# An expert block in a transformer layer: the gated half finished first, and the block's sums as one-pass products of gated rows

**Profile.** One profiled execution on the slowest core, in us unless ns is written; L12 is line 12 of the kernel. 1 busy time (PEld: TensorE's weight loads), 2 busy tenths in 40 slices (PEclk: granted clock), 3 DMA queues, 4 the chain that ended last, 5 costly groups with the idle time before them and its releaser, 6 DMA issues.

```text
span 1287.2 us, 15187 instructions
## 1 busy us (share of the span) xinstructions
PE 1207.2 (94%) x5850; PEld 536.9 (42%) x5851; DVE 372.5 (29%) x737; ACT 185.8 (14%) x360; POOL 59.2 (5%) x89
## 2 busy tenths in 40 slices
PE   5899999889999999999999999999999999999996
PEld 1888655453343433333333333333443333333342
DVE  1944364631321112222111111122211122211114
ACT  2200264110111001110010000011110011101001
POOL 2230053000000000000000000000000000000000
PEclk9899999979999999999999999999999999999998
DMA  9973488309499999999999999999699999999590
GB/s 372 369 208 131 160 258 318 130 27 383 184 415 429 430 428 429 427 429 430 428 429 427 429 430 428 429 428 403 256 416 429 429 427 429 428 428 429 238 391 33
DMA packets 49044, 454.40 MB, mean 353 GB/s; under 512 B 16736, under 2 KB 16776, under 8 KB 20320
## 3 DMA queue, kind: packets, MB, share of 16 engines
q1 hardware_dynamic: 48064, 450.90, 84.7%
q0 software_dynamic: 512, 1.72, 0.4%
q10 hardware_dynamic: 448, 1.50, 0.4%
HBM read 453.06 MB, written 1.05 MB: 353 GB/s over the span
## 4 chain that ended last, share of the span: by engine, by line
PE 52%; DMA 39%; DVE 4%; issue 2%; ACT 1%; SPq 0%; POOL 0%; DVEq 0%; POOLq 0%
DMA ring<-in_moe_w_up 37%; PE pair L1201 23%; PE pair L1248 9%; PE pair L1010 9%; PE pair L1091 2%; DMA ring<-in_ada_w 2%; PE pair L1187 1%; PE pair L1026 1%; PE pair L968 1%; DVE hT_mem L899 1%; PE pair L1036 1%; PE pair L1049 1%; DVE v_mem L905 1%; DVE v_mem L906 1%; PE pair L1135 1%
## 5 line engine op out<-in xcount | busy, mean ns | idle before, releaser
L1201 PE MATMUL pair<-ring,v_mem 128*64 128x512 f32 x2240 | 495.8, 594 | 29.6 <-DMA ring<-in_moe_w_up 29.2
L1201 PEld LDWEIGHTS pair<-ring,v_mem 128*64 128x64 f32 x2240 | 181.1, 137 | 336.0 <-issue 274.5
L1248 PE MATMUL pair<-ring,v_mem 128*64 128x512 f32 x1120 | 248.1, 595 | 1.5
L905 DVE TENSOR_SCALAR v_mem<-pair 128x512 f32<-128x512 f32 x35 | 24.2, 692 | 719.8 <-PE pair L1211 719.8
L1248 PEld LDWEIGHTS pair<-ring,v_mem 128*64 128x64 f32 x1120 | 92.5, 137 | 132.9 <-issue 132.7
L579 ACT ACTIVATE v_mem<-v_mem 128x512 f32<-128x512 f32 x35 | 22.1, 630 | 538.8 <-DVE v_mem L905 538.8
L899 DVE TENSOR_TENSOR hT_mem<-hT_mem,pair 128x512 f32<-128x512 f32 x140 | 89.4, 680 | 8.0 <-PE pair L1187 8.0
L1187 PE MATMUL pair<-v_mem 64*128 64x512 f32 x280 | 78.8, 641 | 3.4 <-ACT v_mem L591 0.8
L1127 PE MATMUL pair<-q_mem,pT_mem 128*64 128x512 f32 x288 | 71.5, 618 | 1.3 <-DVE pT_mem L848 1.3
L379 POOL TENSOR_TENSOR rstd<-ms,neghalf 128x1 f32<-128x1 f32 (+1 forms) x8 | 4.7, 594 | 1071.7 <-DVE ms L627 1071.7
L591 ACT ACTIVATE v_mem<-pair 128x512 f32<-128x512 f32 x35 | 20.9, 597 | 228.7 <-PE pair L1248 228.7
(11 more groups left out here) (217 smaller groups left out, 944.5 us busy)
## 6 DMA issues: line engine op xcount, KB each, us to landing
ring<-in_moe_w_up SPq DMA_DIRECT2D x128, 2048.0 KB, 23.2
ring<-in_moe_w_down SPq DMA_DIRECT2D x64, 2048.0 KB, 20.3
ring<-in_ada_w SPq DMA_DIRECT2D x24, 1024.0 KB, 8.4
ring<-in_na_w_qkv SPq DMA_DIRECT2D x12, 1024.0 KB, 27.4
ring<-in_na_w_o SPq DMA_DIRECT2D x4, 1024.0 KB, 15.1
tokens<-in_na_rpb SPq DMA_DIRECT2D x32, 96.0 KB, 6.4
gain<-in_norm_g POOLq DMA_DIRECT2D x3, 512.0 KB, 5.7
tokens<-in_x SPq DMA_DIRECT2D x1, 1024.0 KB, 5.0
```

The lines of the kernel that those rows point to most:

```text
L905: d.tensor_scalar(glu, bank[0][:, :], LIMIT, None, ALU.min).then_inc(glu_ready, 1)
L1201: last = mm(bank[half][64 * n:64 * n + 64, :], xT[:, k % 4, 64 * (k // 4):64 * (k // 4) + 64], w[:, c0:c0 + HALF], start=k == 0, stop=False)
L1248: last = mm(bank[2][64 * n:64 * n + 64, :], aT[:, j, 64 * half:64 * half + 64], w[:, HALF * n:HALF * n + HALF], start=k == 0, stop=k == KC ...
```

**Starting point.**

| what | value |
|---|---|
| measured time, three runs | median 1287.46 us (1286.85 to 1291.06) |
| the profiled execution | 1288.93 us; span 1287.2 us |
| PE busy | 1207.2 us (94%) |
| DVE, ACT busy | 372.5 us (29%), 185.8 us (14%) |
| chain that ended last | PE 52%, DMA 39%, DVE 4% |
| idle of PE ahead of the up products, for the transfer | 29.2 us |
| matmul instructions of L1187 (combinations and others) | 280, 78.8 us |
| one-pass products of L1010 with 512 columns | 192, one after the other from 107.9 to 151.2 us |

**Reference program.**

```python
def moe(x, w_router, b_router, w_up, b_up, w_down, b_down):
    ...
    gates = jnp.sum(jax.nn.one_hot(top_i, N_EXPERTS, dtype=jnp.float32) * top_w[..., None], axis=1)
    out = jnp.zeros((B * L, D), jnp.float32)
    for e in range(N_EXPERTS):
        hid = xt @ w_up[e] + b_up[e]
        x_glu = jnp.minimum(hid[:, :D_EXPERT], SWIGLU_LIMIT)
        x_lin = jnp.clip(hid[:, D_EXPERT:], -SWIGLU_LIMIT, SWIGLU_LIMIT)
        act = x_glu * jax.nn.sigmoid(SWIGLU_ALPHA * x_glu) * (x_lin + 1)
        y = act @ w_down[e] + b_down[e]
        out = out + gates[:, e:e + 1] * y.astype(jnp.float32)
    return out.astype(x.dtype).reshape(B, L, D)
```

**Modification.** The last up chunk is used for the gated half first: its products and its bias, with a signal of its own, and then those of the linear half. VectorE clamps the gated half and multiplies it by its sigmoid as soon as that half is done, and multiplies by the clamped linear half last. The slot matrix comb holds ones in place of gates; two products of comb with the tokens' gates give a gate for each slot, in a further column of bank 4. ScalarE copies that column out, and scales y by it as it takes y out of PSUM, rounded to the one-pass type (y_high); VectorE makes the rest (y_low, scaled y less y_high). A combination is then four one-pass products of combT with y_high and y_low, accumulated in the same banks, in place of two full float32 ones.

```diff
--- before.py
+++ after.py
@@ -81,6 +81,7 @@
         q_mem = sb("q_mem", [P, KC * TOK])
         qT = q_mem[:, :].rearrange("p (k t) -> p k t", k=KC)
         h2 = q_mem[:, :].rearrange("p (t d) -> p t d", t=2)
+        v_round = also("v_round", [P, 4 * D])
         v_mem = sb("v_mem", [P, 4 * D])
         v = v_mem[:, :].rearrange("p (t d) -> p t d", t=4)
 
@@ -90,8 +91,9 @@
         sig = v_mem[:, 1536:2048]
         act = v_mem[:, 2048:2560]
         aT = v_mem[:, 2560:3072].rearrange("p (j s) -> p j s", j=4)
-        y = v_mem[:, 3072:3584]
-        combT = v_mem[:, 3584:3840].rearrange("p (t s) -> p t s", t=2)
+        y_high, y_low = v_round[:, 3072:3584], hT_low_mem[:, 512:1024]
+        combT = v_round[:, 3584:3840].rearrange("p (t s) -> p t s", t=2)
+        gate_tok, gate_slot = v_mem[:, 3840:3842], v_mem[:, 3842:3843]
         tmp = v_mem[:, 0:2048].rearrange("p (t d) -> p t d", t=2)
         junk = v_mem[:, 2048:3072]
         mod_high, mod = [], []
@@ -197,10 +199,10 @@
         xe_ready, xeT_done = sem("xe_ready"), sem("xeT_done")
         pick_ready, comb_ready = sem("pick_ready"), sem("comb_ready")
         gather_done, xT_ready, combT_done, combT_ready = sem("gather_done"), sem("xT_ready"), sem("combT_done"), sem("combT_ready")
-        up_done, glu_ready, lin_ready = sem("up_done"), sem("glu_ready"), sem("lin_ready")
+        glu_done, up_done, glu_ready, lin_ready = sem("glu_done"), sem("up_done"), sem("glu_ready"), sem("lin_ready")
         sig_ready, pre_ready, act_ready = sem("sig_ready"), sem("pre_ready"), sem("act_ready")
         aT_low, aT_high, aT_dve, aT_act = sem("aT_low"), sem("aT_high"), sem("aT_dve"), sem("aT_act")
-        y_ready = sem("y_ready")
+        y_ready, y_split, slot_gates = sem("y_ready"), sem("y_split"), sem("slot_gates")
         part_done, acc_done = sem("part_done"), sem("acc_done")
         gated, fin_ready = sem("gated"), sem("fin_ready")
 
@@ -582,13 +584,15 @@
                 sc.wait_ge(combT_done, b + 1)
                 if not is_first:
                     sc.wait_ge(part_done, b * 4 + 4)
+                s.activation(gate_slot, bank[4][:, TOK:TOK + 1], ACT.Copy).then_inc(slot_gates, 1)
                 s.activation(combT, bank[4][:, 0:TOK].rearrange("p (t s) -> p t s", t=2), ACT.Copy).then_inc(combT_ready, 1)
                 sc.wait_ge(aT_high, b + 1)
                 s.activation(aT[:, 2:4, :], bank[4][:, 0:TOK].rearrange("p (j s) -> p j s", j=2),
                              ACT.Copy).then_inc(aT_act, 1)
                 take_xT(b + 1)
                 sc.wait_ge(ring_free, b * PER + (EXP + PER))
-                s.activation(y, bank[2][:, :], ACT.Copy).then_inc(y_ready, 1)
+                sc.wait_ge(slot_gates, b + 1)
+                s.activation(y_high, bank[2][:, :], ACT.Copy, scale=gate_slot).then_inc(y_ready, 1)
 
             block_step(0, is_first=True)
             last_block = number_of_blocks(sc)
@@ -851,9 +855,8 @@
             def make_comb(ranks, gates, b):
 
                 for t in range(2):
-                    ins = d.tensor_scalar(comb[:, t, :, :], slot_no[:, :, :], ranks[:, t, bass.ds(b, 1)],
-                                          gates[:, t, bass.ds(b, 1)], ALU.is_equal, ALU.mult)
-                ins.then_inc(comb_ready, 1)
+                    d.tensor_scalar(comb[:, t, :, :], slot_no[:, :, :], ranks[:, t, bass.ds(b, 1)], None, ALU.is_equal)
+                d.tensor_copy(gate_tok.unsqueeze(2), gates[:, :, bass.ds(b, 1)]).then_inc(comb_ready, 1)
 
             def make_bsel(b):
 
@@ -901,24 +904,27 @@
             def block_step(b, is_first=False):
                 ve.wait_ge(gather_done, b + 1)
                 make_pick(rank_col, b + 1)
+                ve.wait_ge(glu_done, b + 1)
+                d.tensor_scalar(glu, bank[0][:, :], LIMIT, None, ALU.min).then_inc(glu_ready, 1)
+                ve.wait_ge(glu_ready, b + 1)
+                ve.wait_ge(sig_ready, b + 1)
+                d.tensor_tensor(glu, glu, sig, ALU.mult).then_inc(pre_ready, 1)
                 ve.wait_ge(up_done, b + 1)
-                d.tensor_scalar(glu, bank[0][:, :], LIMIT, None, ALU.min).then_inc(glu_ready, 1)
                 d.tensor_scalar(lin, bank[1][:, :], LIMIT, -LIMIT, ALU.min, ALU.max).then_inc(lin_ready, 1)
-                ve.wait_ge(glu_ready, b + 1)
+                ve.wait_ge(pre_ready, b + 1)
                 ve.wait_ge(lin_ready, b + 1)
-                d.scalar_tensor_tensor(act, lin, 1.0, glu, ALU.add, ALU.mult).then_inc(pre_ready, 1)
+                d.scalar_tensor_tensor(act, lin, 1.0, glu, ALU.add, ALU.mult).then_inc(act_ready, 1)
                 if not is_first:
                     ve.wait_ge(acc_done, b * 4)
                 add_part(0, b, is_first)
-                ve.wait_ge(pre_ready, b + 1)
-                ve.wait_ge(sig_ready, b + 1)
-                d.tensor_tensor(act, act, sig, ALU.mult).then_inc(act_ready, 1)
                 make_bsel(b + 1)
                 ve.wait_ge(aT_low, b + 1)
                 d.tensor_copy(aT[:, 0:2, :], bank[5][:, 0:TOK].rearrange("p (j s) -> p j s", j=2)).then_inc(aT_dve, 1)
                 add_part(1, b, is_first)
                 ve.wait_ge(combT_done, b + 1)
                 make_comb(rank_col, gate_col, b + 1)
+                ve.wait_ge(y_ready, b + 1)
+                d.scalar_tensor_tensor(y_low, bank[2][:, :], gate_slot, y_high, ALU.mult, ALU.subtract).then_inc(y_split, 1)
 
             block_step(0, is_first=True)
             last_block = number_of_blocks(ve)
@@ -1184,43 +1190,63 @@
                 if banks == (6, 7):
                     pe.wait_ge(acc_done, b * 4 + 2 * t)
                 for n in range(2):
-                    mm(bank[banks[n]][:, :], combT[64 * n:64 * n + 64, t, :], y[64 * n:64 * n + 64, :],
-                       start=True, stop=True).then_inc(part_done, 1)
+                    mm(bank[banks[n]][:, :], combT[64 * n:64 * n + 64, t, :], y_high[64 * n:64 * n + 64, :],
+                       start=True, stop=False)
+                for n in range(2):
+                    mm(bank[banks[n]][:, :], combT[64 * n:64 * n + 64, t, :], y_low[64 * n:64 * n + 64, :],
+                       start=False, stop=True).then_inc(part_done, 1)
 
             def block_step(b, e, is_first=False):
 
 
+                def up(half, k):
+
+                    w = expert_chunk(k // 2)[:, 2 * D * (k % 2):2 * D * (k % 2) + 2 * D]
+                    for n in range(2):
+                        c0 = D * half + HALF * n
+                        last = mm(bank[half][64 * n:64 * n + 64, :], xT[:, k % 4, 64 * (k // 4):64 * (k // 4) + 64],
+                                  w[:, c0:c0 + HALF], start=k == 0, stop=False)
+                    return last
+
+                def add_bias(half):
+
+                    for n in range(2):
+                        c0 = D * half + HALF * n
+                        last = mm(bank[half][64 * n:64 * n + 64, :], bsel, bup_parts[:, c0:c0 + HALF],
+                                  start=False, stop=True)
+                    return last
+
                 pe.wait_ge(xT_ready, b + 1)
-                for k in range(KC):
+                for k in range(KC - 2):
                     if k % 2 == 0:
                         expert_chunk_here(pe, e, k // 2)
-                    w = expert_chunk(k // 2)[:, 2 * D * (k % 2):2 * D * (k % 2) + 2 * D]
-                    for half in range(2):
-                        for n in range(2):
-                            c0 = D * half + HALF * n
-                            last = mm(bank[half][64 * n:64 * n + 64, :], xT[:, k % 4, 64 * (k // 4):64 * (k // 4) + 64],
-                                      w[:, c0:c0 + HALF], start=k == 0, stop=False)
+                    up(0, k)
+                    last = up(1, k)
                     if k % 2 == 1:
                         last.then_inc(ring_free, 1)
                     if is_first and k == 3:
                         make_tables()
+                expert_chunk_here(pe, e, UPS - 1)
                 pe.wait_ge(bsel_ready, b + 1)
-                for half in range(2):
-                    for n in range(2):
-                        c0 = D * half + HALF * n
-                        last = mm(bank[half][64 * n:64 * n + 64, :], bsel, bup_parts[:, c0:c0 + HALF],
-                                  start=False, stop=True)
-                last.then_inc(up_done, 1)
+                up(0, KC - 2)
+                up(0, KC - 1)
+                add_bias(0).then_inc(glu_done, 1)
+                up(1, KC - 2)
+                up(1, KC - 1).then_inc(ring_free, 1)
+                add_bias(1).then_inc(up_done, 1)
 
                 if is_first:
                     start_sums(0)
                 else:
-                    pe.wait_ge(y_ready, b)
+                    pe.wait_ge(y_split, b)
                     pe.wait_ge(combT_ready, b)
                     combine(0, b)
                 pe.wait_ge(comb_ready, b + 1)
                 for t in range(2):
```

(7 more changed lines are left out.)

**Estimate beforehand.** In the expert phase the weight transfer (29.37 us a block) or PE (27.30) sets the pace. Seven middles save 2.7 us, less 0.4 for block 0 and 0.2 at the end: 2.1 less, 1285.4 us, 8 times in 10 within 1283.0 and 1288.4.

**Outcome.** About level: a run takes 0.35% less time than it did.

The changed kernel takes 1282.93 us (median of 8 runs, 1281.87 to 1286.32), the kernel before 1287.37 us (median of 8). The ratio is 0.9965, with a 95% interval from 0.9953 to 0.9977: 4.4 us faster, with an interval from 3.0 to 6.1 us. The forecast was 1285.4 us, 8 times in 10 within 1283.0 and 1288.4.

The account below looks back on a forecast made before the run.

Parts of the forecast that it names:

- a shorter middle: Between a block's last bias product and first down product: about 6.05 us, forecast to become 0.38 us shorter.
- where the time can move: Expert phase: PE savings vanish where PE waits for weights (29.37 us a block); elsewhere PE sets a block, 27.30 us.
- the three pauses of the transfer: The weight transfer pauses only at the three experts with a second block; ordinary middles count only around these.
- A combination of four one-pass products: In the middle, twice a block: 0.63 us in place of 1.06, 0.43 saved each, 0.86 together.
- The wait of the second combination for VectorE's sums: In the middle: about 0.14 us beyond the gather, expected to go, raising the saving from 0.86 to 1.00 us.
- The gate products: In the middle: a cost of two products, four small instructions with their weight loads, estimated at 0.4 us.
- the copy of the slot gates: At the middle's last wait, put ahead of the combT copy: a cost estimated at 0.22 us.
- Block 0: The block without a combination: it was to pay 0.4 us.
- The end: The end of the kernel, where the split stands between copy and product: it was to pay 0.2 us.
- seven middles: About two ordinary middles at each of the first two pauses, three behind the last transfer-bound block: 2.7 us saved.

**Why the prediction was too small.**

The change made the kernel 4.4 us faster (1287.37 to 1282.93 us), where 2.1 us had been forecast; the time lies just outside the range, and the gain is twice what was said. The middle is TensorE's work between the last bias product and the first down product of a block. Two things make the gain by the traces: a shorter middle, which the forecast sized too small and which brings 3.1 us, and an earlier landing of the last part of the weights that TensorE waits for, which was not in the sum at all and brings the rest. The 3.1 us alone would lie just inside the interval of the measured gain (3.0 to 6.1 us), so the second thing rests on the traces and on the run with a delayed chunk below, more than on this one time.

**Right: where the time can move.** The forecast said that TensorE's savings vanish in the wait for the weights in most blocks and count only around the three pauses of the transfer. The period of a transfer-bound block stayed 29.37 us, and TensorE's wait for the weights grew from 29.2 to 41.2 us. From the landing that ends the last transfer-bound stretch to VectorE's last operation, with three middles between them, 83.09 us became 81.93, 1.16 us less: 3 x 0.55 less 0.46 for the longer end gives 1.19.

**Right in mechanism, the size off: the middle.** Forecast 0.38 us shorter, measured 0.55 (block 27.30 to 26.75). A combination of four one-pass products takes 0.66 us in place of 1.06, so 0.40 saved against 0.43 forecast. The wait of the second combination for VectorE's sums went, 0.15 against 0.14. The gate products cost 0.34 against 0.40. The step that was mis-sized is the copy of the slot gates ahead of the combT copy: forecast 0.22 us, measured 0.06, since the two copies start 0.07 us apart (896.65 and 896.72) and overlap. On the four passes of float32, the Trainium skill ("FP8 and Floating Point Precision", section "TensorE Precision Notes") says "True FP32: 4 passes through PE array". The timeline is in line with it: one-pass products of 512 columns follow each other every 0.22 us elsewhere in the kernel before; two overlapping float32 products take 1.06 us, which is four times 0.22 and 0.18 more, and two overlapping pairs of one-pass products 0.66, which is twice 0.22 and 0.22 more.

**Right: the costs beside it, one too small.** Block 0 pays 0.33 us (forecast 0.4). The end pays 0.46 us (forecast 0.2): from the last down product on, 11.20 us became 11.66, as 0.70 of copy and 0.76 of split now stand in front of the last combination. With seven middles of 0.55 these make 3.85 - 0.33 - 0.46, 3.1 us, where the forecast's sum gave 2.1.

**Wrong: that the transfer gives back only what the pauses lose.** The forecast took the weights as one stream and counted only by how much earlier it starts after a pause. It had no term for the parts in which a chunk lands. What TensorE waits for is the last of sixteen parts of the last up chunk; the lag is the time from the mean landing of the sixteen to the last. At the ends of the two stretches in which the transfer sets the pace, that part came 1.41 and 1.50 us behind the mean in one trace of the kernel before, 0.80 and 0.98 in another, and 0.31 and 0.38 in the changed kernel. Each of the two stretches in which the transfer sets the pace (485 to 891 us and 1059 to 1201 us before) hands that difference on. Between the traces, counted in pieces (changed less before, us, first against one trace of before, then against the other):

| piece | against the first | against the second |
|---|---|---|
| up to the down products of block 0 | -0.74 | -0.23 |
| from there to the mean landing that ends stretch 1 | -1.08 | -0.99 |
| lag, stretch 1 | -1.10 | -0.49 |
| from there to the mean landing that ends stretch 2 | -1.10 | -1.22 |
| lag, stretch 2 | -1.12 | -0.60 |
| from there to the end | -1.16 | -1.17 |
| sum | -6.30 | -4.70 |

The first line holds block 0's +0.33; the rest of it, -1.07 and -0.56, lies ahead of anything that the change touches and is scatter of the run. Without it the change is worth 5.2 and 4.1 us by the traces, which brackets the 4.4 of the medians: 3.1 us of it by middles (-3.06), 1.1 to 2.2 us by the lag.

**The main cause.** The change is faster mainly because the middle is shorter: 0.55 us in each of seven middles, less 0.8 us at its two ends, are 3.1 of the 4.4 us. The rest, which the forecast had at nothing, comes from when the first down chunk is issued after a pause, and the shorter middle is what makes that earlier. After a pause the transfer restarts with four up chunks, and about 20 us later it stops a second time, briefly, until the place of the first down chunk is free. This second stop, as lateness of the mean landing, was 0.98 and 0.91 us in the kernel before and 0.38 and 0.35 in the changed one.

Two runs move the second stop alone. With the change complete, its block at 26.75 us, and only the place of the first down chunk given back 0.89 us later, the kernel took 1286.32 us beside 1287.14 for the kernel before: of the 4.4 us 0.8 were left. Against the trace of the changed kernel the mean landings at the ends of the two stretches came 0.7 and 0.8 us later, and the lag rose by 1.2 and 0.9 us, from 0.31 and 0.38 to 1.50 and 1.28; together 3.6. The other way round, in the kernel before with the place of the first up chunk given back 0.86 us later, the second stop went from about 0.9 to about 0.1 us and the lag to 0.54 and 0.47 us; the kernel took 1286.71 us against 1287.14, a difference inside its interval, so there the lag is shown by the trace and the time only fits.

Neither part of the change did it alone. With the gated half first and the old sums the kernel took 1287.02 us (block 27.15), with the new sums and the old order 1286.38 us (block 26.96), each beside 1287.17 for the kernel before; and their lags were 1.19 and 0.78, 1.27 and 1.18 us. With 0.39 us of idle transposes in the changed kernel's middle (block 27.15) it took 1287.84 us.

Open: why the parts spread at a second stop. In the two transfer-bound stretches of the eight traces the lag is 0.7 to 1.5 us where the second stop is 0.70 us or longer, and 0.31 to 0.54 where it is 0.38 or shorter; the lag rises at the stop by 0.2 to 1.2 us in the first group and by 0.2 or less in the second. The size within the first group differs between two traces of the same kernel (1.41 and 0.80 us at the end of the first stretch). At the third pause, which no transfer-bound stretch follows, the rule does not hold throughout: in the second trace of the kernel before the lag fell there from 0.96 to 0.81 us at a stop of 0.99. And a stop is not needed for a part to fall behind: while the second expert is loaded, before the first of these pauses, one part falls about 1 us behind in every trace, that of the changed kernel too, at a full stream. The changed kernel itself has one trace; its eight times, and that its interval lies apart from those of all variants run beside the kernel before, speak for the small lag being the rule in it, but how the 1.3 us beyond the middles divide between lag and scatter is not settled.

**What to carry to other kernels.**

Where the transfer sets the pace in most of a kernel, look at how it restarts after each pause: here a stop of about 1 us left a lag of 0.8 to 1.5 us that stayed for over a dozen blocks, so what a late issue costs was more than the stop itself. A saving on the busiest engine counts once for each release of a buffer that the transfer is waiting for, not once a block. Do not add a small copy at its full length to a wait until a timeline shows it: here 0.22 us were priced and 0.06 measured, as two copies overlapped.

**What the runs showed of the hardware that was not expected.**

The sixteen parts of a 2 MB chunk keep their offsets for a whole saturated stretch: in the kernel before the last up chunk's first and last part lay 2.09 us apart in the sixth expert and 2.12 in the nineteenth, 380 us later, in the changed kernel 0.75 and 0.69. They change at a pause and at a second stop of 0.70 us or longer. They can drift a little: with the gated half first and the old sums, the lag went from 1.04 to 1.19 us within the first stretch. Two copies of ScalarE out of PSUM, 0.17 and 0.38 us long, start 0.07 us apart. Two float32 products with a single column each cost 0.34 us on TensorE, nearly as much as two 128-column transposes (0.37): their four weight loads take 0.53 us by the trace, partly beside other work.
